# Five staging slots instead of two, and the cached values in a free weight buffer

**Profiler page.** How to read it: one execution, slowest core, us unless ns; L and a number is a source line. 1 busy time by engine, 2 the same in 40 slices (tenths; PEclk the granted TensorE clock), 3 DMA queues, 4 the chain that set the end, 5 groups by cost and what they waited for, 6 DMA issues and landing times.

```text
span 3165.3 us, 47105 instructions; the slowest of 8 cores (3084.5 to 3165.3 us)
## 1 busy us (share of the span) xinstructions
PE 2560.7 (81%) x19268; PEld 1339.5 (42%) x19620; DVE 788.1 (25%) x1433; ACT 454.0 (14%) x919; POOL 237.9 (8%) x232
## 2 busy tenths in 40 slices
PE   2789989878638898979966889998953899798895
PEld 2244444335234444445432344444432445444443
DVE  2333112311312321212233332112241322121124
ACT  1411111110111101010112311111020110100011
POOL 0011110000010000000000011110000000000000
PEclk9799999889759899989975999999875899999997
DMA  9199999569798789999972589998649878899971
GB/s 164 14 123 120 116 111 147 84 117 144 123 153 110 104 112 121 102 126 110 131 140 73 67 111 125 121 122 136 98 83 157 107 107 106 112 111 126 101 114 62
DMA packets 389437, 356.97 MB, mean 113 GB/s; under 512 B 4958, under 2 KB 373918, under 8 KB 389226
## 3 DMA queue, kind: packets, MB, share of 16 engines
q0 software_dynamic: 380480, 327.17, 77.8%
q1 hardware_dynamic: 8746, 26.77, 2.7%
HBM read 668.88 MB, written 12.20 MB: 215 GB/s over the span
## 4 chain that ended last, share of the span: by engine, by line
PE 55%; DMA 32%; DVE 5%; issue 4%; ACT 3%; DVEq 0%; ACTq 0%; SPq 0%; POOL 0%; POOLq 0%; another core or an unknown queue 0%
PE accP L288 39%; DMA wbuf<-w_in 13%; DMA wbuf<-w_up 7%; PE accS L291 7%; DMA wbuf<-w_a 3%; DMA X<-cv 3%; DMA xt<-xg 2%; DMA X<-ck 2%; PE accP L811 1%; PE accP L537 1%; PE misc L448 1%; PE accP L350 1%; DMA wbuf<-w_v 1%; DVE scrC L464 1%; PE accP L833 1%
## 5 line engine op out<-in xcount | busy, mean ns | idle before, releaser
L288 PE MATMUL accP<-X,wbuf 128*128 128x512 bf16 x4360 | 1159.1, 389 | 123.5 <-DMA wbuf<-w_up 59.3
L291 PE MATMUL accS<-X,wbuf 128*128 128x66 bf16 x4544 | 889.8, 196 | 15.2 <-DVE Y L1002 2.4
L288 PEld LDWEIGHTS accP<-X,wbuf 128*128 128x128 bf16 x4544 | 452.7, 100 | 707.0 <-issue 189.1
L288 PE MATMUL accP<-Y,wbuf 128*128 128x512 bf16 x2460 | 642.8, 383 | 19.7 <-DVE Y L1006 19.7
L291 PE MATMUL accS<-Y,wbuf 128*128 128x66 bf16 x2560 | 497.5, 194 | 5.8 <-issue 0.2
L291 PEld LDWEIGHTS accS<-X,wbuf 128*128 128x128 bf16 x4544 | 450.0, 99 | 0.0
L288 PEld LDWEIGHTS accP<-Y,wbuf 128*128 128x128 bf16 x2560 | 251.9, 98 | 335.3 <-issue 33.8
L480 DVE TENSOR_TENSOR R<-accP,R 128x512 f32<-128x512 f32 x192 | 132.8, 691 | 627.0 <-PE accS L291 627.0
L288 PE MATMUL accP<-M,wbuf 128*128 128x512 bf16 x984 | 264.6, 387 | 4.5 <-DVE M L719 4.5
L291 PEld LDWEIGHTS accS<-Y,wbuf 128*128 128x128 bf16 x2560 | 251.6, 98 | 0.0
L998 ACT ACTIVATE scrC<-accP 128x512 f32<-128x512 f32 x128 | 76.4, 597 | 919.8 <-PE accS L291 884.2
(11 more groups left out here) (171 smaller groups left out, 1674.1 us busy)
## 6 DMA issues: line engine op xcount, KB each, us to landing
wbuf<-w_in POOLq DMA_DIRECT2D x64, 1024.0 KB, 11.4
wbuf<-w_up POOLq DMA_DIRECT2D x32, 2048.0 KB, 27.4
wbuf<-w_down POOLq DMA_DIRECT2D x32, 2048.0 KB, 16.8
wbuf<-w_mix POOLq DMA_DIRECT2D x8, 2048.0 KB, 19.4
wbuf<-w_q POOLq DMA_DIRECT2D x8, 2048.0 KB, 15.0
wbuf<-w_xo POOLq DMA_DIRECT2D x8, 2048.0 KB, 18.6
X<-ck POOLq DMA_DIRECT2D x16, 1024.0 KB, 9.5
X<-cv POOLq DMA_DIRECT2D x16, 1024.0 KB, 10.8
```

What stands on the lines that cost most here:

```text
L288: ins = e.matmul(accP[i][:, :], lhsT=l, rhs=r, start=(j == 0), stop=(j == n - 1))
L291: ins = e.matmul(aS(i)[:, 0:nsb], lhsT=l, rhs=r, start=(j == 0), stop=(j == n - 1))
```

**Starting point.**

| | before |
|---|---|
| time, median of 2 runs | 3177.19 us (3175.3 to 3179.07) |
| the profiled execution's own time | 3167.05 us |
| its span (slowest core, core 0) | 3165.3 us |
| spans of all cores | 3084.5 to 3165.3 us |
| mean granted TensorE clock, core 0 | 0.891 |
| PE / DVE / ACT / POOL busy | 81% / 25% / 14% / 8% |
| DMA queue of GpSimd (q0), share of 16 engines | 77.8% |
| chain that ended last | PE 55%, DMA 32%, DVE 5%, issue 4%, ACT 3% |

**Task.**

```python
def cross_attn(hn, k, v, w_q, w_xo):
    n, t, _ = hn.shape
    q = (hn @ w_q).reshape(n, t, X_HEADS, X_HEAD_DIM)
    s = jnp.einsum("bthd,bmhd->bhtm", q, k).astype(jnp.float32) * (X_HEAD_DIM ** -0.5)
    p = jax.nn.softmax(s, axis=-1).astype(v.dtype)
    o = jnp.einsum("bhtm,bmhd->bthd", p, v).reshape(n, t, D_MODEL)
    return o @ w_xo

def layer(x, ...):
    xn = rmsnorm(x, norm_mix_g)
    u, v, bg, cg, xin, ga, gb = jnp.split(xn @ w_in, IN_SPLITS, axis=-1)
    ...
    h = x + merged @ w_mix_out
    h = h + cross_attn(rmsnorm(h, norm_x_g), k_mem, v_mem, w_q, w_x_out)
    h = h + jnp.square(jax.nn.relu(rmsnorm(h, norm_mlp_g) @ w_up)) @ w_down
    return h, v, conv_state
```

**Patch.** The staging ring for `x` and `y` gets three more slots, in `scrB`; the aliases at both ends of a group order them against the other uses of `scrB`. The values get two slots of their own in the one weight buffer that holds no pending weights during attention, and their first two loads are put right after the first transposes of keys in program order.

```diff
+        STG = [xt[:, 0, :], xt[:, 1, :], scrB[:, 0:1024], scrB[:, 1024:2048], scrB[:, 2048:3072]]
+        STG_KEYS = [("xt", 0), ("xt", 1), ("stg", 2), ("stg", 3), ("stg", 4)]
...
-            S.alias(PHA_KEYS + ["vraw"], ATT_KEYS)
             S.alias(["R"], [("Rf", k) for k in range(KC)])
-            S.alias(["vraw"], PHA_KEYS)
+            S.alias(STG_KEYS[2:], ATT_KEYS + PHA_KEYS + ["vraw"])
...
-                    s = hn % 2
+                    sl = hn % len(STG)
                     hn += 1
-                    S.dma("sp", lambda e, r0=r0, rows=rows, h=h, s=s:
-                          e.dma_start(out=xt[0:rows, s, :], in_=xg[g, r0:r0 + rows, h * 1024:(h + 1) * 1024]),
-                          writes=[("xt", s)])
-                    to_feature_major(xt[:, s, :], rows, R, "R", r0, h * 8, 8, ("xt", s))
+                    S.dma("sp", lambda e, r0=r0, rows=rows, h=h, sl=sl:
+                          e.dma_start(out=STG[sl][0:rows, :], in_=xg[g, r0:r0 + rows, h * 1024:(h + 1) * 1024]),
+                          writes=[STG_KEYS[sl]])
+                    to_feature_major(STG[sl], rows, R, "R", r0, h * 8, 8, STG_KEYS[sl])
+            S.alias(PHA_KEYS + ["vraw"], STG_KEYS[2:] + ATT_KEYS)
...
+            bfree = (mode["si"] + NBUF - 1) % NBUF
+            wfl = wbuf[:, bfree, :, :].rearrange("p k c -> p (k c)")
+            vvr = [wfl[:, r * 4096:(r + 1) * 4096].rearrange("p (m d) -> p m d", m=2) for r in range(2)]
+            VKEYS = [("vring", 0), ("vring", 1)]
+            S.alias(VKEYS, [("wbuf", bfree)])
+
+            def ld_v(seq, r):
+                S.dma("pool", lambda e, seq=seq, r=r: e.dma_start(
+                    out=vvr[r], in_=cv[seq, :, :].rearrange("(m p) d -> p m d", p=P)), writes=[VKEYS[r]])
...
             emit_T(0)
+            ld_v(8 * g + 0, 0)
+            ld_v(8 * g + 1, 1)
             for n in range(len(items)):
...
                 emit_S(n)
-            ld_kv(cv, 8 * g + 0, 0)
-            ld_kv(cv, 8 * g + 1, 1)
...
-                                           lhsT=kvr[r][:, mt, j * P:(j + 1) * P],
+                                           lhsT=vvr[r][:, mt, j * P:(j + 1) * P],
...
-                S.op("pe", fpv, reads=[("kbX", r), "pTs"], writes=OKEYS)
+                S.op("pe", fpv, reads=[VKEYS[r], "pTs"], writes=OKEYS)
                 if b + 2 < 8:
-                    ld_kv(cv, 8 * g + b + 2, r)
+                    ld_v(8 * g + b + 2, r)
...
             S.alias(XKEYS, [("kbX", 0), ("kbX", 1)])
+            S.alias([("wbuf", bfree)], VKEYS)
...
+            S.alias(STG_KEYS[2:], ATT_KEYS + PHA_KEYS + ["vraw"])
...
-                    s = hn2 % 2
+                    s = hn2 % len(STG)
...
-                        o_ = xt[0:rows, s, r4 * P:(r4 + 4) * P]
+                        o_ = STG[s][0:rows, r4 * P:(r4 + 4) * P]
...
-                        out=y_o[g, r0:r0 + rows, h * 1024:(h + 1) * 1024], in_=xt[0:rows, s, :]),
-                        reads=[("xt", s)])
+                        out=y_o[g, r0:r0 + rows, h * 1024:(h + 1) * 1024], in_=STG[s][0:rows, :]),
+                        reads=[STG_KEYS[s]])
```

More of the change, by code:

```diff
@@ L1045, in group @@
                         eng = ev_eng()
-                        o_ = xt[0:rows, s, r4 * P:(r4 + 4) * P]
+                        o_ = STG[s][0:rows, r4 * P:(r4 + 4) * P]
                         i_ = tb[0:rows, :]
                         if eng == "act":
-                            ew("act", lambda e, o_=o_, i_=i_: e.copy(out=o_, in_=i_), [tkey], [("xt", s)])
+                            ew("act", lambda e, o_=o_, i_=i_: e.copy(out=o_, in_=i_), [tkey], [STG_KEYS[s]])
                         else:
                             ew("dve", lambda e, o_=o_, i_=i_: e.tensor_copy(out=o_, in_=i_), [tkey],
-                               [("xt", s)])
+                               [STG_KEYS[s]])
                     S.dma("sp", lambda e, r0=r0, rows=rows, h=h, s=s: e.dma_start(
-                        out=y_o[g, r0:r0 + rows, h * 1024:(h + 1) * 1024], in_=xt[0:rows, s, :]),
-                        reads=[("xt", s)])
+                        out=y_o[g, r0:r0 + rows, h * 1024:(h + 1) * 1024], in_=STG[s][0:rows, :]),
+                        reads=[STG_KEYS[s]])
         def dump_R():
```

**Predicted.** The prediction took TensorE to wait for transfers where the change acts, so earlier starts count. Its terms, 25 + 17 + 7 + 9 = 58 us, less 7 us, gave 3126 us as the likeliest time, range 3100 to 3160.

**Effect.** Faster: a run takes 1.6% less time than it did.

The change made the kernel 1.6% faster: the ratio of the times is 0.9839, with a 95% interval of 0.9804 to 0.9874, about 51 us of 3180. The median is 3133.96 us (3115.23 to 3336.27, 11 runs) against 3181.74 us (3172.29 to 3407.58, 10 runs) in the same comparison; the medians are over all runs, while the ratio leaves disturbed ones out.

The account below looks back on a forecast made before the run.

Parts of the forecast that it names:

- 25 us for the values: Value loads of both groups: two loads move ahead and one wait period of four goes in each, 25 us in all.
- 17 between the groups: Staging ring between the groups: stores and loads of two slots leave transposes waiting; five slots were to save 17 us.
- 7 at the end: End of the kernel: with the wider staging ring the stores leave the chain of waits, about 7 us.
- 9 at the start: Start of the kernel: loads of x win less because weights keep the DMA engines 0.72 busy, about 9 us.
- less 7 for what might be given back: Whole kernel: 7 us taken off for cores competing for memory and a slightly later ck load.
- one period of four goes, about 12.5 us: Values, each group: of four waits about 12.9 us apart, one goes because the first two loads move ahead, about 12.5 us.
- a deeper ring alone would bring nothing there: Values' stretch, first group: the DMA engines are full, so only moving the first two loads ahead gains.
- first loads starting under the last transposes of y: Between the groups: with five slots the second group's x loads can start under the first group's last transposes; within 17 us.
- The risks named: Early values delay the keys by as much as they save, and w_up waits lengthen: about 3185 us, slower by under 2%.
- The third slab of w_xo: Weight load still coming after the values, with two slabs ahead of it; it should not be missed.
- the other danger: Slowest core: denser weight traffic lengthens the waits for w_up; with delayed keys, about 3185 us.

**Why the time came out as it did, and where the prediction was right or wrong.**

**The main cause.** Ten pieces of x come in and ten of y go out at the ends of each group, and with two staging slots the transposes on TensorE waited for almost every pair. Five slots took most of those waits away: between the groups one store and two loads are left in the chain of waits, where there had been five of each. With the ring alone, the values loaded as before, the kernel took 0.985 of the time before (0.9802 to 0.9898); with the whole change it took 0.9839 (0.9804 to 0.9874). In medians over eight cores the stretches that it touches fell by 46 us: 14.4 at the start, 7.1 and 14.0 between the groups, 10.7 at the end. The early value loads add 9.4 us (5.9 in the first group, 3.5 in the second).

**The sum was right, and its parts were not.** The prediction forecast 3126 us, 51 us less than the 3177 it knew, and the measured gain is 51 us. It had 25 us for the values, 17 between the groups, 7 at the end and 9 at the start, less 7 for what might be given back. Measured: 9.4, 21.1, 10.7 and 14.4 us. An overestimate of 16 us and three underestimates of 4 to 5 us nearly cancelled, 55.6 us measured in the stretches against a sum of 58. That the total came out was luck.

**The values: the step that failed.** The prediction said that two of eight loads move ahead, so "one period of four goes, about 12.5 us" in each group. Two loads' worth of transfer did go, about 6.8 us each. But the stream of value loads had begun, before, while TensorE still transposed the last keys: 5.1 us ahead of the end of those transposes (899.82 against 904.9 us). After, the third load goes into a slot that is free only when the first values have been used, so the stream begins 4.3 us behind that end (892.47 against 888.2 us), and in the 16 us before it the DMA engines were 0.43 busy. Measured from the end of those transposes, the stream is 15.6 us shorter (39.1 against 54.7 us) and starts 9.3 us later, which leaves 6.3 us between the two cores profiled as the slowest; the median over eight cores is 5.9 us in the first group and 3.5 us in the second. When the loads of sequences 2 and 3 were given the keys' own slots, so that they again went out under the last keys, the stretch fell from 44.9 and 45.5 us to 37.6 and 34.5 us, 13 and 14.5 us less than in the kernel before, which is the term that the prediction had meant, and the kernel took 0.9779 of the time before. The interval of that ratio, 0.9704 to 0.9854, still holds the 0.9839 of the change, so the further gain is shown by the stretches and not by the whole time.

**The rate behind it was read rightly.** The DMA engines' share of 1.00 in the values' stretch said that a deeper ring alone would bring nothing there. With two slots and with four a load took 6.5 to 6.9 us, counted from the first issue to the last landing over the number of loads (8 in 54.7 us before, 6 in 39.1 us after, 6 in 41.3 us with four slots). Each reads 2 MiB of float32, so that is 305 to 322 GB/s read by one core while the others are at the same loads at about the same time. (The GB/s of the profile's stretches count the bytes as written, here half as many, since the loads cast to bf16: 159 in the stretch of the values before.) Whether the engines or the memory set that rate, no run here shows. The Trainium skill, "HBM Reference", section Specifications (TRN2), gives about 358 GB/s per core when both cores of a pair stream; the trace stays below that figure and near it, and no run here had a single core active.

**The start: 9 us forecast, 14.4 measured.** The prediction took the busy DMA engines as a reason for a smaller gain. It read a share of 0.72, which is the mean of 75 us; while x came in, in the kernel before, the share was 1.00, and that did not limit the gain. The stretches, first the kernel before on core 0, then the kernel after on core 5:

```profile
25.00:72.00 47.00, 15.74 (x72) 13.58 (x72) 5.54 (x9) 6.36 (x10) 1.15 (x1) 0.99 1.00 193
```

```profile
25.00:58.00 33.00, 17.10 (x79) 14.09 (x78) 5.96 (x9) 6.36 (x10) 0.00 (x0) 1.00 1.09 230
```

The engines were full before and after (the view gives shares above 1 as well). The step from 193 to 230 GB/s is no proof of a faster rate: x is not cast and the weights are, so a stretch with more of x in it shows more bytes written. What changed is whose bytes went first: the x loads went from 40 to 25 us between the first and last transposes of x, and the fourth weight load, which waits for the third to land, was issued at 63.9 us instead of 51.8 (medians over eight cores); with the values alone changed it was 51.4, with the ring alone 63.0. Those weights are not needed until about 137 us, and from 88 to 130 us the engines then moved nothing, so the delay costs nothing. The Trainium skill, "DMA: Bandwidth & Descriptors", section Queues, rings and completion order, says that an engine takes turns between the queues that have work; the trace agrees with that, in that x came in faster and the weights later once five loads of x were waiting instead of two. That the deeper queue lost its turn less often is a likely reading of it, but no run here isolated the turns.

**Between the groups: 17 us forecast, 21.1 measured, and partly for another reason.** The prediction counted on the second group's first loads starting under the last transposes of y. They did not: in the kernel after, the last of those transposes began at 1630.3 us and the first load of x was issued at 1633.92, because the ten stores stand ahead of it in the same queue (start us, us, instruction):

```profile
1630.79 2.85 SPq L1067 DMA_DIRECT2D y<-scrB  x3
1633.92 1.44 SPq L511 DMA_DIRECT2D xt<-xg  x2
```

From the last transposes of y to the first of x it took 11.9 us before and 11.0 after. The gain came from inside: the transposes of y fell from 27.7 to 20.6 us and those of x from 28.7 to 15.8 us. With the ring widened for the loads alone the second of these came (16.3 us) and the first did not (27.6 us), so neither depends on the other.

**The risks named.** The early value loads did not delay the keys: the transposes of keys took 52.7 us against 52.8 in the first group. The third slab of w_xo was not missed: from the last value matmul to the first stage of the MLP it was 81.7 us both before and after. The 7 us put aside for what the cores take from each other can be neither shown nor ruled out: the stretches give 56 us and the whole kernel 51, with an interval of 40 to 62 us. TensorE's waits for w_up, which the prediction named as the other danger, came to 37.4 us in the mean over eight cores before and 46.8 after. But with the values alone changed they were 50.4, with the ring alone 48.3 and with the ring for the loads alone 51.9, so they do not grow with the time gained; with one profiled execution of each kernel, scatter and a real cost can't be told apart.

**What to carry to other kernels.**

Where loads run at the rate of the DMA engines, prefetching the first few gains their transfer time less what the stream behind them starts later (here 15.6 us less 9.3): look for the engine's last issue before the gap and for which buffer the next load waits, and let the next load take the buffer that comes free first. Where transposes and short transfers alternate through two slots, count every wait in the chain: here a wider ring took nearly all of them, loads and stores each for themselves, even while another queue kept the DMA engines full. A sum that comes out right may be made of terms that do not, so take the stretches apart before using one of its terms again.

**What the runs showed of the hardware.**

Full DMA engines did not mean that a second queue could gain nothing: with their share at 1.00 before and 1.09 after, the loads of x took 25 us instead of 40 (between first and last transposes) once five were outstanding, and the third weight load landed about 12 us later.

With more transfers in flight each one takes longer: between the groups the store that stood in the chain took 2.6 to 3.5 us through two slots and 6.7 us through five, and the loads there 3.3 to 5.2 us against 6.5 to 7.7 us, while the rate over that stretch rose from 176 to 269 GB/s, for the same 10 MB (57 us at 176 GB/s, 37 us at 269). The stretches, first the kernel before, then the kernel after:

```profile
1638.00:1695.00 57.00, 29.74 (x147) 24.55 (x148) 12.75 (x19) 9.77 (x18) 0.00 (x0) 0.59 0.53 176
```

```profile
1619.00:1656.00 37.00, 21.37 (x140) 19.54 (x140) 12.16 (x19) 9.37 (x16) 0.00 (x0) 0.75 0.88 269
```

A longer median time to landing is no sign that a change has hurt.
